# Expert slots in lots of two instead of four, with TensorE's share summed in the lot's own step

## The chip, the core and the metric

The kernel runs on one core of a Trainium2 chip. The metric is device time in microseconds (us); the kernel before takes 4517.83 us, the median of three runs (4513.41 to 4517.97). PE is TensorE, DVE is VectorE, ACT is ScalarE, POOL is GpSimd, SP is SyncE.

## The reference

One layer of a streaming encoder on two groups of tokens (16 meta tokens and a prompt of 1024; 32 new tokens against a cache of 1040), all f32: a projection, two kinds of attention over 8 heads each, gates and two projections, then a product-key mixture of single-neuron experts.

```
n = rms_norm(x); fq,fk,fv,ff,sq,sk,sv,ga,gb = split(n @ w_in)          # D_MODEL = 1024
y_fox = softmax(fq.fk/8 + C[t] - C[s], s <= t) @ fv                    # forgetting attention
y_sb  = (sigmoid(z) * prod_{s<j<t}(1 - sigmoid(z_tj)), s < t) @ sv     # stick breaking, in log space
h = x + (sigmoid(ga) * (y_fox @ w_o_fox) + sigmoid(gb) * (y_sb @ w_o_sb)) @ w_out

def peer_ffn(xt):                                  # xt = rms_norm(h)
    q = (xt @ w_peer_q)                            # 8 heads x 2 halves x 128
    v1,i1 = top_k(q[:,:,0] @ sub_keys_1.T, 16); v2,i2 = top_k(q[:,:,1] @ sub_keys_2.T, 16)
    sc,ci = top_k(all 16*16 sums v1+v2, 16)
    eidx  = i1[ci // 16] * 128 + i2[ci % 16]       # one of 16384 experts
    g     = softmax(sc)                            # 8 heads x 16 = 128 experts a token
    act   = gelu(einsum('thkd,td->thk', expert_u[eidx], xt))
    return einsum('thk,thkd->td', g * act, expert_v[eidx])
out = h + peer_ffn(rms_norm(h))
```

The key and value rows and the log-forget rows are outputs too.

## The kernel before, in words

`project` makes all projections and stores queries, keys and gates to DRAM. `stream` does the rest. The 1072 tokens are nine tiles of up to 128 (tile 8 holds the 32 samples), taken in five waves: tile 0; 1 and 2; 3 and 4; 5 and 6; 7 and 8. A wave is an **attention** of 32 steps, one unit (head, tile, kind) each with the kinds fox and stick breaking (SB) in turn, and then a **merge** of 28 steps: outputs, y 0, y 1, merged, h 0, h 1, norm, turned, eight "queries", two "halves", ten "experts". At the end of the merge it is known which 128 experts each token of the wave needs.

An expert **slot** is one expert for each of 128 tokens: GpSimd gathers 128 rows of 8 KB (`expert_uv`, u and v side by side, 1 MiB) by an indirect DMA into one of NU = 9 buffers `uv` (`gather`, line 776). There are 1056 slots: 128 for each of tiles 0 to 7 and 32 packed ones for the samples. While wave g does attention and merge, the slots of wave g-1's tiles are worked off beside it, spread evenly over the 60 steps by `Plan.lots`; the slots of tiles 7 and 8 remain for a tail, `Plan.rest`. What is done with a **lot** of LOT slots:

- DVE `dot(b)`: for each slot the product of u and the normed row, summed (line 1249), into `dots`.
- ACT `gelus(b)`: the gelu of the lot's dots (line 1100).
- DVE `weigh(b)`: times the gate weights (line 1260); for the slots with `on_dve` also `held += w * v` (line 1273; 1271 for a tile's first slot).
- ACT `diagonals(b)`: for each other slot a 128x128 diagonal matrix of its weights (line 1093), ND = 4 buffers `diag`.
- PE `background(b)`: diagonal times v, 4 matmul records a slot, summed in PSUM `pv` (line 869).

A buffer is gathered into anew once `held` or `pv` has taken its v. `close(t)` adds both sums into the output tile.

The order on each engine is the order of the code; engines are tied by semaphores alone. In attention step s, PE does `values(s-2)` (line 851), `turn(s-1)` (839), `scores(s+2)` (822, 826) and then its lots (`beside`). DVE does `invert(s-1)`, `exponents(s+1)` and then, for each lot, `dot` and `weigh`. ACT does `magnitudes(s+1)` (1043 to 1047; SB only), `turn_out(s-1)` (1071), `probabilities(s)` (1055 or 1059), `take_output(s-2)` (1082), its lots, and loads the exponential's table (1130); the gelu's table is loaded ahead of the first gelu of a step. In a merge step each engine does the step's own work and then its lots. PE's and ACT's part of the sums runs one lot behind: beside lot b stand `diagonals(b-1)` (in `ahead`, before the step's gelu) and `background(b-1)`.

Most steps of waves 2 to 4 have one lot of four, and every second step of wave 1.

Of the kernel before, what the change touches and what calls it, by code (L numbers as in the profile page):

```python
# [44 lines left out]
NK = 128  # L45
# [1 line left out]
PAIRS = HEADS // 2  # L47
PW = 2 * DH

LOT = 4  # L50
NU = 9
ND = 4
LOTS = NK // LOT
# [391 lines left out]
class Plan:  # L445
# [54 lines left out]
        self.rest = range(self.tiles[-1][0] * LOTS, ALL_SLOTS // LOT)  # L500

    def on_dve(self, k):
        j = k % NK
        return j % LOT == 0 or (j % LOT == 1 and j // LOT % 2 == 1)


def merge_steps(tiles):
# [25 lines left out]
def stream(nc, io, dram, keep, consts):  # L533


    plan = Plan()
# [6 lines left out]
    with ExitStack() as ctx:  # L543
# [142 lines left out]
        with nc.Block() as block:  # L686
# [123 lines left out]
            def _(pe):  # L810
# [45 lines left out]
                def background(b):  # L856

                    t = tile_of(b * LOT)
                    for k in range(b * LOT, (b + 1) * LOT):
                        if plan.on_dve(k):  # L860
                            continue
                        n = pe_slots[k]
                        first, last = pe_slots[t * NK], pe_slots[slots_to(t)] - 1
                        if n == first and t:
                            pe.wait_ge(ended, t)
                        pe.wait_ge(uv_in[k % NU], 16 * (k // NU + 1))
                        pe.wait_ge(diag_made, n + 1)
                        for c in range(2):
                            mm = nc.tensor.matmul(pv[:, c * BANK:(c + 1) * BANK], diag[n % ND][:],  # L869
                                                  uv[k % NU][:, 1, c * BANK:(c + 1) * BANK], start=n == first, stop=n == last)  # L870
                        mm.then_inc(valued, 1)
# [8 lines left out]

                def beside(step):
                    for b in plan.lots.get(step, ()):
                        if b:
                            background(b - 1)

                def attend(g):
                    n0, units = plan.first[g], plan.end[g] - plan.first[g]
# [132 lines left out]
                    attend(g)  # L1020
                    merge(g)
                for b in plan.rest:
                    background(b - 1)
                background(plan.rest[-1])
                fold()

            @block.scalar
            def _(act):
                step = Chain(act, act_step)
# [69 lines left out]
                        act.wait_ge(weighted, b - 1)  # L1099
                    nc.scalar.activation(gel[b % 2][:], dots[b % 2][:], ACT.Gelu).then_inc(gelu, 1)  # L1100

                def ahead(step):
                    for b in list(plan.lots.get(step, ()))[:1]:
                        if b:
                            diagonals(b - 1)

                def behind(step):
                    for i, b in enumerate(plan.lots.get(step, ())):
                        if i:
                            diagonals(b - 1)  # L1110
                        gelus(b)

                def attend(g):
                    n0, units = plan.first[g], plan.end[g] - plan.first[g]
                    nc.scalar.preload_act_table_set("natural_log_exp_and_others")
                    for s in range(-2, units + 2):
                        inside = 0 <= s < units
                        if 0 <= s + 1 < units:
                            magnitudes(n0 + s + 1)
                        if 0 < s <= units:  # L1120
                            turn_out(n0 + s - 1)
                        if inside:
                            probabilities(n0 + s)
                            ahead(("attend", g, s))
                        if s >= 2:
                            take_output(n0 + s - 2)
                        if inside:
                            behind(("attend", g, s))
                            if plan.lots.get(("attend", g, s), ()):
                                nc.scalar.preload_act_table_set("natural_log_exp_and_others")  # L1130

                def merge(g):
# [41 lines left out]
                                             ACT.Copy).then_inc(q_out, 1)  # L1174

                    for s, step in enumerate(merge_steps(tiles)):
                        ahead(("merge", g, s))
                        if step[0] == "outputs":
                            take_outputs()
                        elif step[0] == "merged":  # L1180
                            take_merged()
                        elif step[0] == "norm":
                            norm()
                        elif step[0] == "turned":
                            take_normed()
                        elif step[0] == "queries":
                            take_queries(step[1])
                        elif step[0] == "experts" and step[2] == EXPERT_PARTS - 2:
                            t = tiles[step[1]]
                            r = query_rows(t)  # L1190
                            act.wait_ge(shifted, t + 1)
                            nc.scalar.activation(ex[0:r], ex[0:r], ACT.Exp).then_inc(expd, 1)
                        behind(("merge", g, s))

                for g in range(len(WAVES)):
                    attend(g)
                    merge(g)
                for b in plan.rest:
                    diagonals(b - 1)
                    gelus(b)  # L1200
                diagonals(plan.rest[-1])

            @block.vector
            def _(dve):
                step = Chain(dve, dve_step)
# [46 lines left out]
                def weigh(b):  # L1252
# [6 lines left out]
                        dve.wait_ge(summed, dve_slots[(b - 1) * LOT])  # L1259
                    nc.vector.tensor_tensor(w[:], gel[b % 2][:], lot_gates(b), ALU.mult).then_inc(weighted, 1)  # L1260
                    dve.wait_ge(weighted, b + 1)
                    if b * LOT - t * NK == LOT and t:
                        close(t - 1)
                    for k in range(b * LOT, (b + 1) * LOT):
                        if not plan.on_dve(k):
# [280 lines left out]
```

## Time and profile before

| | |
|---|---|
| three runs | 4517.97, 4517.83, 4513.41 us |
| profiled execution, its own time | 4516.97 us |
| its span | 4515.2 us |
| mean granted clock of TensorE | 0.841 of full speed |
| busy: PE, DVE, ACT, POOL | 74%, 61%, 27%, 32% |
| DMA moved | 1331.91 MB, 294 GB/s over the span |

The stages begin and end at these times of the span: projections and wave 0 to 959 us; wave 1's attention to 1198, its merge to 1504; wave 2's attention to 1908, merge to 2310; wave 3's attention to 2732, merge to 3133; wave 4's attention to 3664, merge to 4058; the tail, 457 us, to the end. A merge begins with line 913, and an attention just behind the last line 1377 of the merge ahead of it. PE's busy time counts pipelined matmuls, and their ends are modelled. A wait is put down to what came last; `arena` is one large tensor that holds all attention and merge tiles, so a row is told by its line.

### The profile page before, as it was taken

Reading aid. Unit: us, or ns where it says so; the run is one execution under the profiler, and the core shown is the slowest. Engines: PE = TensorE matmul, PEld = TensorE weight load, DVE = VectorE, ACT = ScalarE, POOL = GpSimd, SP = SyncE. Lnnn points to the kernel's source line nnn. Section 1 sums busy time; section 2 is a strip of 40 time slices with the busy share of each in tenths; the row PEclk is TensorE's granted clock in tenths of the full one; section 3 lists DMA queues with packets and bytes.
Section 4 is the critical chain, followed back from the end, with each engine's and each line's share of the span. In section 5 each row is a group of like instructions: output and inputs, shape, how many; then the busy total and the mean of one; then the engine's idle time right before and its main releaser. Section 6 shows DMA issues by size and latency. Waiting matters only on the chain.

```text
span 4515.2 us, 32805 instructions
## 1 busy us (share of the span) xinstructions
PE 3340.2 (74%) x10062; PEld 1694.6 (38%) x10062; DVE 2758.0 (61%) x5414; ACT 1212.7 (27%) x2631; POOL 1455.5 (32%) x1213
## 2 busy tenths in 40 slices
PE   6799997739894688789458888865767678645564
PEld 4344443524452244436124444532433334312221
DVE  1200001167559887757988784799767666996665
ACT  1111101225310355411136551111545421110110
POOL 0111001013222344333434442443323334444553
PEclk9999998767897788889779889987887789877787
DMA  3122111449986799999899999988888799979997
GB/s 124 55 77 93 63 67 35 173 163 363 358 303 233 288 411 398 372 378 386 327 347 398 395 372 366 392 345 328 329 314 334 282 374 378 385 296 376 420 420 283
DMA packets 251084, 1331.91 MB, mean 295 GB/s; under 512 B 29880, under 2 KB 73144, under 8 KB 104448
## 3 DMA queue, kind: packets, MB, share of 16 engines
q0 software_dynamic: 163232, 1142.47, 63.7%
q1 hardware_dynamic: 87680, 187.35, 11.6%
q8 instruction: 83, 1.36, 0.1%
q14 instruction: 89, 0.73, 0.0%
HBM read 1294.07 MB, written 35.10 MB: 294 GB/s over the span
## 4 chain that ended last, share of the span: by engine, by line
DVE 25%; PE 24%; DMA 15%; ACT 7%; issue 7%; SPq 3%; POOL 1%; ACTq 0%; DVEq 0%; POOLq 0%
PE pv L869 11%; DMA uv<-expert_uv,rows_u 10%; DVE uv L1249 10%; PE pb L978 4%; SPq L700 3%; PE pb L951 3%; DVE held L1273 2%; PE pb L926 2%; DMA arena<-w_stream 2%; PE pb L851 2%; DMA arena<-out_sv_p 2%; PE pb L822 1%; POOL uv L776 1%; DMA uv<-expert_uv,rows_pk 1%; DVE arena L1319 1%
## 5 line engine op out<-in xcount | busy, mean ns | idle before, releaser
L776 POOL DMA_INDIRECT uv<-expert_uv,rows_u x1024 | 1319.9, 1289 | 2298.2 <-PE pv L869 1379.8
L869 PE MATMUL pv<-uv,diag 128*128 128x512 f32 x2640 | 1515.7, 732 | 721.8 <-ACT diag L1093 639.0
L1249 DVE CUSTOM_DVE_ANT_0 uv<-uv,nr 128x1024 f32<-128x1024 f32 x1056 | 1244.1, 1220 | 311.6 <-DMA uv<-expert_uv,rows_u 271.9
L869 PEld LDWEIGHTS pv<-uv,diag 128*128 128x128 f32 x2640 | 604.2, 238 | 1523.4 <-issue 1438.0
L248 PE MATMUL ps<-win,xg 128*128 128x512 f32 (+1 forms) x1440 | 630.6, 596 | 0.0
L1100 ACT ACTIVATE gel<-dots 128x4 f32<-128x4 f32 x264 | 54.2, 205 | 1885.6 <-DVE dots L1249 1885.5
L1273 DVE SCALAR_TENSOR_TENSOR held<-uv,wgt,held 128x1024 f32<-128x1024 f32 x387 | 497.3, 1285 | 13.7 <-DVE wgt L1260 0.3
L822 PE MATMUL pb<-arena 64*128 64x512 f32 (+6 forms) x544 | 247.0, 564 | 197.7 <-DMA arena<-out_sv_p 118.9
L248 PEld LDWEIGHTS ps<-win,xg 128*128 128x128 f32 (+1 forms) x1440 | 260.9, 184 | 342.8 <-issue 342.5
L372 DVE TENSOR_SCALAR ffz<-ffz 128x72 f32<-128x72 f32 x1 | 0.2, 198 | 502.6 <-ACT ffa L314 502.6
L851 PEld LDWEIGHTS pb<-arena 128*128 128x128 f32 (+3 forms) x1728 | 210.9, 181 | 95.7 <-issue 64.7
L851 PE MATMUL pb<-arena 128*128 128x64 f32 (+3 forms) x1728 | 224.4, 272 | 22.2 <-ACT o L1082 19.8
L978 PE MATMUL pb<-arena 128*128 128x256 f32 (+2 forms) x1280 | 236.9, 344 | 1.1 <-ACT arena L1165 1.1
L1093 ACT ACTIVATE diag<-ident,wgt 128x128 f32<-128x128 f32 x660 | 220.5, 389 | 59.8 <-DVE wgt L1260 32.4
L304 ACT ACTIVATE stage<-ps,rstd 128x512 f32<-128x512 f32 (+1 forms) x90 | 61.8, 687 | 610.5 <-PE ps L248 610.5
L978 PEld LDWEIGHTS pb<-arena 128*128 128x128 f32 x1280 | 212.0, 192 | 34.0 <-issue 13.9
L822 PEld LDWEIGHTS pb<-arena 64*128 64x128 f32 (+1 forms) x544 | 90.8, 197 | 303.2 <-DMA arena<-out_sv_p 108.6
L1239 DVE SCALAR_TENSOR_TENSOR arena<-arena 128x272 f32<-128x272 f32 (+5 forms) x72 | 59.8, 831 | 179.6 <-ACT arena L1047 163.5
L1071 ACT ACTIVATE arena<-pb 128x512 f32<-128x512 f32 (+2 forms) x224 | 94.2, 453 | 277.9 <-PE pb L839 252.2
L1100 ACT ACT_TABLE_LOAD x129 | 165.5, 1283 | 2.3
L839 PE MATMUL pb<-ident,arena 128*128 128x128 f32 (+3 forms) x864 | 129.0, 281 | 44.5 <-ACT arena L1071 41.6
L926 PE MATMUL pb<-arena 128*128 128x512 f32 (+1 forms) x288 | 135.3, 627 | 17.5 <-DMA arena<-w_stream 15.2
(163 smaller groups left out, 2612.6 us busy)
## 6 DMA issues: line engine op xcount, KB each, us to landing
arena<-w_stream SPq DMA_DIRECT2D x80, 1024.0 KB
win<-w_main SPq DMA_DIRECT2D x10, 2048.0 KB, 8.8
uv<-expert_uv,rows_u POOLq DMA_INDIRECT x1024
scratch_gates<-stage POOLq DMA_DIRECT2D x32, 256.0 KB, 2.3
arena<-scratch_gates SPq DMA_DIRECT2D x8, 1024.0 KB, 20.5
xg<-x_t SPq DMA_DIRECT2D x8, 536.0 KB, 7.5
arena<-scratch_c_p SPq DMA_DIRECT2D x8, 520.0 KB
xr<-x SPq DMA_DIRECT2D x8, 512.0 KB, 4.3
```

The source lines that it names most:

```text
L248: mm = nc.tensor.matmul(ps[n % NPS][0:rows_of(t), :], xg[:, k, t * P:t * P + rows_of(t)], win[:, c % 2, k, :], start=k == 0, stop=k == KD - 1)
L700: here = lambda dst, src: sp.dma_start(dst, src).then_inc(pair_in[b], 16)
L776: pool.indirect_dma_start(out=uv[k % NU][:].rearrange("p a n -> p (a n)"), out_offset=None, in_=io["expert_uv"][:, :], in_offset=bass.Indi ...
L822: mm = nc.tensor.matmul(pb[0:r, m % 3, 0:c1 - c0], qt[k][pair % 2][half, tj * P:tj * P + r], kt[k][pair % 2][half, c0:c1], start=True, sto ...
L851: mm = nc.tensor.matmul(po[0:r], probt[n % 2][0:w, slot, 0:r], vt[k][pair % 2][0:w, slot, hh * DH:(hh + 1) * DH], start=j == 0, stop=j == ...
L869: mm = nc.tensor.matmul(pv[:, c * BANK:(c + 1) * BANK], diag[n % ND][:], uv[k % NU][:, 1, c * BANK:(c + 1) * BANK], start=n == first, stop ...
L926: mm = nc.tensor.matmul(pb[0:r, ti * 2 + k, :], ot[:, k * 4 + f, ti * P:ti * P + r], wring[n % NW][:, f * BANK:(f + 1) * BANK], start=f == ...
L978: mm = nc.tensor.matmul(pb[:, 4 + h % 2, half * 2 * P:half * 2 * P + width], wring[n % NW][:, (f * 2 + half) * P:(f * 2 + half + 1) * P], ...
L1093: nc.scalar.activation(diag[n % ND][:], ident[:], ACT.Copy, scale=wgt[b % 2][:, k % LOT:k % LOT + 1]).then_inc(diag_made, 1)
L1100: nc.scalar.activation(gel[b % 2][:], dots[b % 2][:], ACT.Gelu).then_inc(gelu, 1)
L1249: nc.vector.tensor_tensor_reduce(out=u, in0=u, in1=row[:], scale=1.0, scalar=0.0, op0=ALU.mult, op1=ALU.add, accum_out=dots[b % 2][:, k % ...
L1273: nc.vector.scalar_tensor_tensor(out=held[t % 2][:], in0=v, scalar=w[:, k % LOT:k % LOT + 1], in1=held[t % 2][:], op0=ALU.mult, op1=ALU.ad ...
```

## The change

LOT goes from 4 to 2, so 264 lots become 528, two in most steps of waves 2 to 4 and one in each step of wave 1 (the 896 slots beside the waves and the 160 of the tail stay). DVE still sums three slots of eight into `held`: 0, 3 and 6 of eight instead of 0, 4 and 5, which puts one, one, none and one of them in four successive lots. `background` and `diagonals` of a lot move into the lot's own step: PE does `background(b)` where it did `background(b-1)`, and ACT does `diagonals(b)` right behind `gelus(b)`. `close(t-1)` moves from the second lot of tile t to its first. GpSimd's `store_tile` and `load_tile`, counted in lots, come at slots 10 and 24 of a tile instead of 20 and 48.

```diff
-LOT = 4
+LOT = 2
@@ Plan.on_dve
-        j = k % NK
-        return j % LOT == 0 or (j % LOT == 1 and j // LOT % 2 == 1)
+        return k % 8 in (0, 3, 6)
@@ tensor: beside
                     for b in plan.lots.get(step, ()):
-                        if b:
-                            background(b - 1)
+                        background(b)
@@ scalar
-                def ahead(step):
-                    for b in list(plan.lots.get(step, ()))[:1]:
-                        if b:
-                            diagonals(b - 1)
-
-                def behind(step):
-                    for i, b in enumerate(plan.lots.get(step, ())):
-                        if i:
-                            diagonals(b - 1)
+                def beside(step):
+                    for b in plan.lots.get(step, ()):
                         gelus(b)
+                        diagonals(b)
@@ scalar: attend
                             probabilities(n0 + s)
-                            ahead(("attend", g, s))
                         if s >= 2:
                             take_output(n0 + s - 2)
                         if inside:
-                            behind(("attend", g, s))
+                            beside(("attend", g, s))
@@ scalar: merge
-                        ahead(("merge", g, s))
...
-                        behind(("merge", g, s))
+                        beside(("merge", g, s))
@@ vector: weigh
-                    if b * LOT - t * NK == LOT and t:
+                    if b * LOT == t * NK and t:
                         close(t - 1)
```

The tail's loops on PE and ACT change in the same way. Line numbers shift by one to twelve: 869 is 868 after, 1093 is 1090, 1100 is 1097.

ScalarE, two attention steps of wave 3, before. Gelu of a lot, table of the exponential, the next step's `turn_out` and `probabilities`, and only then the diagonals of that lot (`wgt0` belongs to `gel0`):

```order
L1100 ACTIVATE gel0<-dots0 128x4
L1130 ACT_TABLE_LOAD
L1071 ACTIVATE arena<-pb 128x512
L1071 ACTIVATE arena<-pb 128x384
L1073 ACTIVATE arena<-pb 16x128
L1059 ACTIVATE arena<-arena 128x912
L1093 ACTIVATE diag1<-ident,wgt0 128x128
L1093 ACTIVATE diag2<-ident,wgt0 128x128
L1093 ACTIVATE diag3<-ident,wgt0 128x128
L1082 ACTIVATE o10<-pb 128x64
L1100 ACT_TABLE_LOAD
L1100 ACTIVATE gel1<-dots1 128x4
```

The same place after:

```order
L1097 ACTIVATE gel1<-dots1 128x2
L1090 ACTIVATE diag2<-ident,wgt1 128x128
L1120 ACT_TABLE_LOAD
L1068 ACTIVATE arena<-pb 128x512
L1068 ACTIVATE arena<-pb 128x384
L1070 ACTIVATE arena<-pb 16x128
L1056 ACTIVATE arena<-arena 128x912
L1079 ACTIVATE o10<-pb 128x64
L1097 ACT_TABLE_LOAD
L1097 ACTIVATE gel0<-dots0 128x2
L1090 ACTIVATE diag3<-ident,wgt0 128x128
L1090 ACTIVATE diag0<-ident,wgt0 128x128
```

Each diagonal now stands directly behind its own gelu and ahead of the table load. Between the last gelu of a step and the first of the next, ACT waits for PE once, in `turn_out` (1071, 1068 after).

TensorE, the first "queries" steps of wave 2's merge, before (L978 is a step's queries, L991 the scores of the head ahead, `uv` the slot's buffer):

```order
L978 MATMUL pb<-arena 128x256 x16
L869 MATMUL pv<-uv6,diag3 128x512 x2
L869 MATMUL pv<-uv7,diag0 128x512 x2
L978 MATMUL pb<-arena 128x256 x16
L991 MATMUL pb<-skt,arena 128x128 x4
```

And after:

```order
L976 MATMUL pb<-arena 128x256 x16
L868 MATMUL pv<-uv1,diag2 128x512 x2
L868 MATMUL pv<-uv3,diag3 128x512 x2
L868 MATMUL pv<-uv4,diag0 128x512 x2
L976 MATMUL pb<-arena 128x256 x16
L989 MATMUL pb<-skt,arena 128x128 x4
```

In the same place between two queries stand sums of slots that lie four and more further on in the ring of nine: those whose dots VectorE does in this very step.

ScalarE in the same steps, before (L1173 copies the step's queries out of PSUM):

```order
L1173 ACTIVATE arena<-pb 128x512 [waits q_ready]
L1100 ACTIVATE gel<-dots 128x4 [waits weighted,dotted]
L1093 ACTIVATE diag<-ident,wgt 128x128 [waits valued,weighted]
L1093 ACTIVATE diag<-ident,wgt 128x128 [waits valued] x2
L1173 ACTIVATE arena<-pb 128x512 [waits q_ready]
```

And after:

```order
L1163 ACTIVATE arena<-pb 128x512 [waits q_ready]
L1097 ACTIVATE gel<-dots 128x2 [waits weighted,dotted]
L1090 ACTIVATE diag<-ident,wgt 128x128 [waits valued,weighted]
L1097 ACTIVATE gel<-dots 128x2 [waits weighted,dotted]
L1090 ACTIVATE diag<-ident,wgt 128x128 [waits valued,weighted]
L1090 ACTIVATE diag<-ident,wgt 128x128 [waits valued]
L1163 ACTIVATE arena<-pb 128x512 [waits q_ready]
```

The copy of the queries, which waits for PE, stands ahead of the step's gelus as before; two gelus and their diagonals now follow it.

## Rows read from the trace of the kernel before

**Rows 1.** Windows by stage: each engine's busy us (instructions), then clock, DMA share, GB/s.

```profile
959.00:1198.00 239.00, 196.11 (x592) 99.90 (x592) 159.81 (x274) 124.06 (x298) 72.36 (x73) 0.73 0.89 340
1504.00:1908.00 404.00, 318.73 (x1045) 167.25 (x1046) 315.37 (x487) 210.93 (x442) 173.54 (x140) 0.83 0.95 381
2310.00:2732.00 422.00, 342.20 (x1233) 185.88 (x1234) 345.39 (x496) 240.35 (x462) 180.36 (x144) 0.88 0.96 380
3133.00:3664.00 531.00, 378.86 (x1502) 191.96 (x1503) 368.87 (x512) 256.22 (x508) 172.89 (x144) 0.79 0.84 322
```

**Rows 2.** A wait over the whole execution: us in total, times, longest us.

```profile
DVE uv L1249 <- DMA uv<-expert_uv,rows_u: 271.9, 166, 14.5
```

**Rows 3.** The same wait in waves 2, 3 and 4's attentions and the tail.

```profile
DVE uv L1249 <- DMA uv<-expert_uv,rows_u: 37.1, 25, 5.3
...
DVE uv L1249 <- DMA uv<-expert_uv,rows_u: 17.9, 11, 5.3
...
DVE uv L1249 <- DMA uv<-expert_uv,rows_u: 58.9, 16, 14.5
...
DVE uv L1249 <- DMA uv<-expert_uv,rows_u: 100.9, 82, 6.3
```

**Rows 4.** Timeline of one pair of attention steps, wave 3: start us, busy us, [idle before].

```profile
2542.98 0.21 ACT L1100 ACTIVATE gel<-dots 128x4 f32<-128x4 f32 x1 [2.77 <-DVE dots L1249]
2543.41 1.28 DVE L1273 SCALAR_TENSOR_TENSOR held<-uv,wgt,held 128x1024 f32<-128x1024 f32 x1
2548.39 1.11 DVE L1239 SCALAR_TENSOR_TENSOR arena<-arena 128x912 f32<-128x912 f32 x1 [3.70 <-ACT arena L1047]
2552.65 1.22 DVE L1249 CUSTOM_DVE_ANT_0 uv<-uv,nr 128x1024 f32<-128x1024 f32 x1
2557.35 0.21 ACT L1100 ACTIVATE gel<-dots 128x4 f32<-128x4 f32 x1 [4.68 <-DVE dots L1249]
2557.66 1.81 PE L851 MATMUL pb<-arena 128*128 128x64 f32 x14
2560.15 0.98 ACT L1071 ACTIVATE arena<-pb 128x512 f32<-128x512 f32 x2 [1.29 <-PE pb L839]
2560.31 0.15 DVE L1219 RECIPROCAL stat<-stat 128x1 f32<-128x1 f32 x1
2562.55 3.67 PE L869 MATMUL pv<-uv,diag 128*128 128x512 f32 x8 [0.39 <-ACT diag L1093]
2562.82 1.28 ACT L1100 ACT_TABLE_LOAD   x1
2567.90 1.23 DVE L1249 CUSTOM_DVE_ANT_0 uv<-uv,nr 128x1024 f32<-128x1024 f32 x1 [1.94 <-DMA uv<-expert_uv,rows_u]
2569.17 0.20 ACT L1100 ACTIVATE gel<-dots 128x4 f32<-128x4 f32 x1 [5.07 <-DVE dots L1249]
```

**Rows 5.** Timeline of ScalarE in the tail: two gelus, two lots apart.

```profile
4279.85 0.20 ACT L1100 ACTIVATE gel<-dots 128x4 f32<-128x4 f32 x1 [8.55 <-DVE dots L1249]
...
4299.80 0.21 ACT L1100 ACTIVATE gel<-dots 128x4 f32<-128x4 f32 x1 [8.54 <-DVE dots L1249]
```

**Rows 6.** The page: one of the costliest groups of instructions.

```profile
L1093 ACT ACTIVATE diag<-ident,wgt 128x128 f32<-128x128 f32 x660 | 220.5, 389 | 59.8 <-DVE wgt L1260 32.4
```

**Rows 7.** Timeline of wave 2's merge.

```profile
1973.66 13.90 PE L951 MATMUL pb<-arena 128*128 128x512 f32 x32
...
2030.35 0.21 ACT L1100 ACTIVATE gel<-dots 128x4 f32<-128x4 f32 x1 [0.86 <-DVE dots L1249]
2045.64 7.07 PE L978 MATMUL pb<-arena 128*128 128x256 f32 x32
2066.14 0.89 DVE L1315 MAX8 arena<-pb 128x8 f32<-128x128 f32 x4 [6.82 <-PE pb L991]
...
2071.16 1.23 DVE L1249 CUSTOM_DVE_ANT_0 uv<-uv,nr 128x1024 f32<-128x1024 f32 x1 [0.18 <-DVE arena L1327]
...
2150.49 0.21 ACT L1100 ACTIVATE gel<-dots 128x4 f32<-128x4 f32 x1 [9.29 <-DVE dots L1249]
```

More of the change, by code:

```diff
@@ L1022, in _ @@
                 for b in plan.rest:
-                    background(b - 1)
-                background(plan.rest[-1])
+                    background(b)
                 fold()
@@ L1198, in _ @@
                 for b in plan.rest:
-                    diagonals(b - 1)
                     gelus(b)
-                diagonals(plan.rest[-1])
+                    diagonals(b)
             @block.vector
```

## The prediction, made before the changed kernel had run

> **What bounds the kernel now.** I read the windows by stage first, then the waits, then one pair of attention steps and one merge in the timeline. The windows [rows 1] show that no engine is full beside the waves: VectorE is busy 315 of 404 us and 345 of 422 us in the attentions of waves 2 and 3. The DMA engines are the fullest: 0.95 and 0.96 of the time there, 0.84 in wave 4's attention. So two things stand close together, VectorE's own chain and the gathers. The waits weigh them: VectorE waits for a gathered slot 272 us in all [rows 2], 37, 18 and 59 us of them in the attentions of waves 2 to 4 and 101 in the tail [rows 3], so about 170 us lie beside the waves.
>
> The pair of steps shows VectorE's chain [rows 4]. Between the last gelus of two steps lie 14.37 us (2542.98 to 2557.35, a step with SB exponents) and 11.82 us (to 2569.17, a fox step, with 1.94 us of waiting for a gather in it). Without that wait the pair takes 24.25 us. Wave 3's attention has 16 pairs and two lots more (7 us each: four dots 4.70, 1.5 sums of 1.28, 0.43): 16 x 24.25 + 14 = 402 us, and with its gather waits (18 us, [rows 3]) 420, where the stage has 422. So this reading accounts for the stage.
>
> The tail is the gathers': two lots later is 19.95 us later [rows 5], eight slots of 1 MiB, 420 GB/s.
>
> **The change, part by part.**
>
> *Round trips.* VectorE ends a lot's dots, waits for the gelu and weighs: 0.43 us from the gelu's start to the first sum (2542.98 to 2543.41, [rows 4]). 264 lots more, of them 224 beside the waves: 96 us there. In the tail eight slots cost VectorE 9.4 us of dots (2 x 4.70), 3.8 us of sums and now 4 x 0.43: 14.9 us, under the gathers' 19.95; PE's five slots are 9.2 us, 18.4 at half clock. So the tail stays at 0. Were the gathers infinitely fast it would cost 1 us a lot pair, no more. The number of `held` sums stays three of eight.
>
> *SB magnitudes.* Behind the last gelu of a step ACT now first waits for the weights and makes 1.25 diagonals of 0.39 us [rows 6]: it gets to the table load 0.7 us later, at T+0.92 (T is the gelu's start). VectorE sits waiting there already (3.70 us, [rows 4]), so it is all on the path.
>
> *The new loop through PE.* This is the largest term. PE's lots stand ahead of the next step's `values` and `turn`, and they now need diagonals of this step's last dots. Queued behind the waiting sum are `values`, `turn` and `scores`. ACT's `turn_out` waits for `turn`, behind it stand `probabilities`, `take_output`, the table load and the next step's first gelu, and VectorE waits for that. Before, PE's sums were ready long ago and the first gelu came after four dots; now it comes after two.
> Fox step: diagonal done T+0.8; 1.25 slots at 1.84 us (3.67 for two, [rows 4]) T+3.1; from the start of `values` (2557.66) to `turn_out` (2560.15) 2.5, T+5.6; from there to the table load (2562.82) 2.67 less the diagonals 0.8, T+7.5; load 1.28, gelu at T+8.8. VectorE: 0.43, 0.75 sums 0.96, exponents 2.2 (2560.31 to 2569.17 less 1.94 and 4.70), two dots 2.4: ready at T+6.0. It waits 2.8 us. Then the second lot: 0.43 + 0.96 + 2.4 = 3.8, T+12.6. Before: 9.88.
> SB step: exponents start T+5.41+0.7, take 4.26 (2548.39 to 2552.65), two dots 2.4: T+12.8; ACT is free at about T+9.6, so no wait. Second lot: T+16.6. Before: 14.37.
> The pair is 29.2 us, 4.95 more, at full clock. At half clock PE's part doubles (4.8 more in the fox step, 0.9 in the SB step). PE stood at half clock a quarter of wave 3's attention (clock 0.88, [rows 1]); since it now waits more, I take 40%: 2.2 us a pair.
> Wave 3's attention: 16 x 31.4 + 4 lots x 3.8 = 517, +95. Wave 2's has smaller tiles: 404 less 37 of gather waits [rows 3], + 16 x (4.5 + 2.2): 474, +70. Wave 4's: 80 + 35, less part of its 59 us of gather waits [rows 3], which come with late loads of keys (clock 0.79, DMA 0.84): +75. Wave 1's has one lot a step and short tiles; its first gelu is its only one, the loop through PE is about 6.6 us in a fox step against a present pair of 13, and its clock is 0.73: +60. Sum of attentions: +300.
>
> *Merge.* In a queries step ACT's copy of the queries stands ahead of the gelus and PE's queries stand behind the lots of the step before. So a step is a chain: T+3.1, queries 7.07 [rows 7], copy 0.6, gelu, second lot 3.8: 14.6 us. In three of the eight VectorE also takes the best halves of scores made behind these very queries: scores 1.0, picking 5.0 (2066.14 to 2071.16), dots 2.4: 22.4 us. 5 x 14.6 + 3 x 22.4 + 3.8 = 144 us, against 120 (gelus at 2030.35 and 2150.49, eight steps): +24, and +15 for half clock in part. In y 1, h 0, h 1 and turned, PE's block (13.90 us for two weight chunks, [rows 7]) ran beside VectorE's lot (7 us); now it starts behind it: 3 + 9 + 7 + 8 = +27, the 3 because a weight chunk is awaited there anyway. The expert steps: 13 lots x 0.43, and a few us of gather waits that go: 0. A merge costs +65; wave 1's with half the lots +40, wave 4's with a small second tile +55. Sum: +225.
>
> *Earlier buffers, `close`, stores.* A slot's buffer comes free a step sooner, which removes gather waits; that is in the sums above. `close` and the stores move by a few slots with PE's last sum just done: between -2 and +3 us a tile, taken as 0.
>
> Sum: 4516.97 + 300 + 225 = 5042 us; the profiled execution is 0.9 us off the median. Bounds: with the full clock everywhere each attention is 35 us less and each merge 15 (some 60 + 35 + 40 + 25 and 165), about +325; at half clock throughout, +1130 (below).
>
> **Rivals.**
> *The ring decides, faster.* The gathers take over 0.9 of the time and GpSimd waits for buffers; sums in the own step free five of eight buffers a step earlier. If ACT and PE keep up, 170 us of VectorE's waits go and 96 us of round trips come: 4443 us. Against it: VectorE, not the gather, is late in the worked pair (1.94 of 26.2 us). The Trainium skill, Perfetto Trace Analysis, Identifying the Most-Contended Engine, says that the same gap repeating can mean too few buffers, which speaks for this rival; the trace has such gaps, but small ones. 7%.
> *Only the round trips, about as before.* The loop through PE has slack I don't see: 96 + 64 SB steps x 0.7 = 141, less some 100 of gather waits: 4560 us. It needs PE's sums to be ready inside 2 us, which two dots don't give. 8%, a quarter of it within 0.2%.
> *The clock falls.* PE now idles between short pieces in every step. In wave 1, where it is busy 196 of 239 us, the clock is only 0.73, against 0.88 in wave 3 [rows 1]. If it stays at 1.2 GHz, attention pairs get 5.7 more instead of 2.2 and the PE blocks of a merge double (queries 75, the rest 55): attentions 510, merges 620, 5650 us. 11%, and its neighbourhood is why the range reaches above.
> The Trainium skill, TensorE: Matmul & The Clock Gate, HAM oscillation, says that waits between batches of matmuls put the array back to 1.2 GHz, batch after batch. By that rule the last rival would hold in every step. The trace agrees in part: 0.73 and 0.79 where PE waits for others, never a stage at 0.5.
>
> **The numbers.** The forecast's case has 74%; its own spread is about 200 us to both sides, since one late microsecond a step is 240 us over four waves. Range 4840 to 5300: it leaves out the first two rivals, the third in full, and little of the forecast's. A measurement of this kernel tells 0.2% (9 us) from no change. Faster 0.07, within 0.2% 0.02, slower 0.91.
>
> **What would show it.** In the attentions, gelu to gelu near 13 and 17 us, VectorE waiting for ACT's gelu (line 1097) in fox steps, some 3 us each, hundreds in all; waits for gathers beside the waves near zero; DMA share there near 0.8; wave 3's attention above 480 us. In the merges, VectorE waiting for gelus through the queries, eight steps in about 145 to 160 us. The tail unchanged at 457 us within 10. The forecast is wrong if VectorE's waits for gelus stay near 0.4 us a lot, or if gather waits remain.

## The result, and the profile after

| | before | after |
|---|---|---|
| median (lowest to highest of 4 runs), us | 4517.90 (4513.41 to 4521.27) | 5064.23 (5056.67 to 5064.42) |
| ratio, 95% interval | | 1.1206, 1.1186 to 1.1225 |
| span of the profiled execution, us | 4515.2 | 5062.5 |
| mean granted clock of TensorE | 0.841 | 0.809 |

The change costs 546 us; 5042 was predicted. Stage by stage (lengths in us, from the profiled executions; the stages are bounded as before):

| | start | att 1 | merge 1 | att 2 | merge 2 | att 3 | merge 3 | att 4 | merge 4 | tail |
|---|---|---|---|---|---|---|---|---|---|---|
| before | 959 | 239 | 306 | 404 | 402 | 422 | 401 | 532 | 393 | 457 |
| after | 964 | 333 | 373 | 466 | 477 | 510 | 473 | 587 | 452 | 428 |
| difference | +5 | +94 | +67 | +62 | +75 | +88 | +72 | +55 | +59 | -29 |

The windows of the four attentions, cut within some us of these bounds, columns as in [rows 1]:

```profile
963.00:1297.00 334.00, 230.81 (x601) 118.10 (x601) 165.86 (x296) 171.67 (x348) 79.72 (x76) 0.67 0.70 257
...
1672.00:2135.00 463.00, 346.92 (x1054) 172.55 (x1052) 314.80 (x512) 226.14 (x475) 166.56 (x143) 0.80 0.88 334
...
2613.00:3122.00 509.00, 372.87 (x1236) 192.37 (x1235) 345.94 (x523) 254.97 (x494) 171.08 (x145) 0.83 0.84 316
...
3596.00:4182.00 586.00, 410.70 (x1508) 199.08 (x1506) 368.83 (x539) 269.93 (x542) 163.91 (x145) 0.76 0.78 293
```

VectorE's work is the same (345.94 us busy in wave 3, 345.39 before), yet the stage is 88 us longer. The DMA share fell from 0.96 to 0.84, the clock from 0.88 to 0.83. So every engine stands idle more. The waits over the whole execution say for what (total, times, longest):

```profile
DVE wgt L1248 <- ACT gel L1097: 630.9, 528, 15.2
...
DVE arena L1227 <- ACT arena L1044: 249.3, 67, 6.6
DVE arena L1391 <- PE pb L924: 152.3, 18, 22.2
DVE arena L1405 <- PE pb L949: 147.7, 18, 16.4
DVE arena L1303 <- PE pb L989: 128.3, 16, 17.3
...
DVE uv L1237 <- DMA uv<-expert_uv,rows_u: 78.3, 76, 2.3
```

In the kernel before, the gathers' wait was 271.9 us [rows 2], and the two waits for ScalarE stood at:

```profile
DVE arena L1239 <- ACT arena L1047: 163.5, 62, 4.3
...
DVE wgt L1260 <- ACT gel L1100: 99.6, 262, 7.2
```

The three for PE's weight chunks and scores (lines 924, 949 and 989 after) were 90.0, 114.1 and 61.9 us. VectorE traded its waits for gathers for waits on its own results coming back. The 78.3 us of waits for gathers that are left all lie in the tail.

One fox step of wave 3 shows the loop, with the rows that close the SB step behind it. Columns are start, busy, instruction, and the idle time before it with its releaser; compare [rows 4].

```profile
2851.74 0.20 ACT L1097 ACTIVATE gel<-dots 128x2 f32<-128x2 f32 x1 [1.72 <-DVE dots L1237]
...
2852.18 0.40 ACT L1090 ACTIVATE diag<-ident,wgt 128x128 f32<-128x128 f32 x1 [0.23 <-DVE wgt L1248]
...
2855.10 1.81 PE L850 MATMUL pb<-arena 128*128 128x64 f32 x14
...
2857.59 0.98 ACT L1068 ACTIVATE arena<-pb 128x512 f32<-128x512 f32 x2 [3.71 <-PE pb L838]
...
2859.68 1.28 ACT L1097 ACT_TABLE_LOAD   x1
2860.97 0.20 ACT L1097 ACTIVATE gel<-dots 128x2 f32<-128x2 f32 x1
2861.21 0.16 DVE L1248 TENSOR_TENSOR wgt<-gel,gw 128x2 f32<-128x2 f32 x1 [3.33 <-ACT gel L1097]
...
2865.01 0.20 ACT L1097 ACTIVATE gel<-dots 128x2 f32<-128x2 f32 x1 [3.21 <-DVE dots L1237]
...
2865.99 2.84 PE L868 MATMUL pv<-uv,diag 128*128 128x512 f32 x4 [2.09 <-ACT diag L1090]
...
2870.63 0.98 DVE L1227 SCALAR_TENSOR_TENSOR arena<-arena 128x784 f32<-128x784 f32 x1 [3.90 <-ACT arena L1044]
...
2879.61 0.20 ACT L1097 ACTIVATE gel<-dots 128x2 f32<-128x2 f32 x1 [1.72 <-DVE dots L1237]
```

T, the start of the SB step's last gelu, is 2851.74. The diagonal is done at T+0.84, PE comes to `values` at T+3.36, `turn_out` starts at T+5.85, the table load at T+7.94, the first gelu at T+9.23. It has no idle time ahead of it: ACT was late, and VectorE had sat 3.33 us. The second gelu follows at T+13.27. Before, a fox step took 9.88 us without its gather wait.

The merge of wave 2, in its queries:

```profile
2288.37 0.20 ACT L1097 ACTIVATE gel<-dots 128x2 f32<-128x2 f32 x1 [3.21 <-DVE dots L1237]
...
2289.35 3.75 PE L868 MATMUL pv<-uv,diag 128*128 128x512 f32 x4 [1.61 <-ACT diag L1090]
...
2300.30 0.60 ACT L1163 ACTIVATE arena<-pb 128x512 f32<-128x512 f32 x1 [11.09 <-PE pb L976]
2300.79 0.20 ACT L1097 ACTIVATE gel<-dots 128x2 f32<-128x2 f32 x1
...
2301.76 1.95 PE L868 MATMUL pv<-uv,diag 128*128 128x512 f32 x4 [1.50 <-ACT diag L1090]
...
2444.58 0.20 ACT L1097 ACTIVATE gel<-dots 128x2 f32<-128x2 f32 x1 [3.21 <-DVE dots L1237]
```

Each step is the chain sum, queries, copy, gelu, and again. From the last gelu ahead of the queries (2288.37) to the last in them (2444.58) lie 156.2 us, 120 before [rows 7]. The same four matmuls of one slot take 3.75 us at one place and 1.95 at the other, a ratio of 1.9, though PE had stood for about as long right ahead of them (1.61 and 1.50 us): these short sums run now at the lower, now at the upper of the two clock levels (1.2 and 2.4 GHz; the granted clock is 0.50 in the window of the first and 1.00 in that of the second). Ahead of the slow one PE had been working in pieces of 1.0 to 3.7 us, ahead of the fast one in the queries' block of 7.4. Over the execution the sums' line shows what that adds:

```profile
L868 PE MATMUL pv<-uv,diag 128*128 128x512 f32 x2640 | 1739.5, 810 | 1193.7 <-ACT diag L1090 1131.0
```

Before, the same 2640 matmuls had 1515.7 us and waited 639.0 us for diagonals.

In the tail, four lots of two are as long as two of four were [rows 5]:

```profile
4830.21 0.20 ACT L1097 ACTIVATE gel<-dots 128x2 f32<-128x2 f32 x1 [4.15 <-DVE dots L1237]
...
4850.17 0.20 ACT L1097 ACTIVATE gel<-dots 128x2 f32<-128x2 f32 x1 [4.15 <-DVE dots L1237]
```

19.96 us for eight slots, 19.95 before: the pace is still the gathers'. Most of the tail's 29 us lie in two places. One is where a tile is closed, in the kernel before:

```profile
4088.98 0.21 ACT L1100 ACTIVATE gel<-dots 128x4 f32<-128x4 f32 x1 [10.06 <-DVE dots L1249]
...
4091.95 11.42 PE L869 MATMUL pv<-uv,diag 128*128 128x512 f32 x20 [19.80 <-DVE hb L1283]
...
4103.03 1.23 DVE L1249 CUSTOM_DVE_ANT_0 uv<-uv,nr 128x1024 f32<-128x1024 f32 x1 [6.33 <-DMA uv<-expert_uv,rows_u]
...
4107.21 0.20 ACT L1100 ACTIVATE gel<-dots 128x4 f32<-128x4 f32 x1 [11.05 <-DVE dots L1249]
```

PE may sum nothing of the new tile until `close` has read the old tile's sum (19.80 us of standing), so its buffers are not freed, and VectorE then waits for a gather: 18.2 us for four slots, where the pace is 10.0. The tail has two such places, 18.2 and 19.2 us; after the change they take 11.2 and 12.3, 14 us less. At the end, 23.3 us pass from the last gelu to the end of the span before and 13.2 after: 3.4 us of the difference lie ahead of the last `held` and `pv` being added, and 6.6 in GpSimd's closing DRAIN, which takes 9.37 us before and 2.75 after. The 5 us that are left I have not placed.

### The profile page after: what moved, and what is told of

It is laid out like the page before. It is cut to its first block, busy times and chain, and to the rows that moved or that the text cites. A ratio compares the mean times of both kernels' runs of the same rounds, so it can differ in the third digit from the quotient of the medians.

```text
span 5062.5 us, 34412 instructions
## 1 busy us (share of the span) xinstructions
PE 3570.5 (71%) x10062; PEld 1736.1 (34%) x10062; DVE 2799.9 (55%) x5678; ACT 1348.0 (27%) x2925; POOL 1363.4 (27%) x1213
## 4 chain that ended last, share of the span: by engine, by line
PE 29%; DVE 26%; ACT 11%; issue 9%; DMA 8%; SPq 2%; another core or an unknown queue 0%; POOL 0%; ACTq 0%; DVEq 0%
PE pv L868 14%; DVE uv L1237 11%; PE pb L976 5%; DMA uv<-expert_uv,rows_u 4%; PE pb L850 3%; PE pb L924 3%; PE pb L949 2%; ACT L1097 2%; ACT gel L1097 2%; SPq L699 2%; DVE arena L1228 1%; DVE wgt L1248 1%; ACT diag L1090 1%; DVE held L1261 1%; DMA uv<-expert_uv,rows_pk 1%
## 5 line engine op out<-in xcount | busy, mean ns | idle before, releaser
L868 PE MATMUL pv<-uv,diag 128*128 128x512 f32 x2640 | 1739.5, 810 | 1193.7 <-ACT diag L1090 1131.0
L775 POOL DMA_INDIRECT uv<-expert_uv,rows_u x1024 | 1230.9, 1202 | 2944.3 <-PE pv L868 1729.1
L868 PEld LDWEIGHTS pv<-uv,diag 128*128 128x128 f32 x2640 | 623.2, 253 | 2163.4 <-issue 2100.7
L1237 DVE CUSTOM_DVE_ANT_0 uv<-uv,nr 128x1024 f32<-128x1024 f32 x1056 | 1255.0, 1220 | 110.7 <-DMA uv<-expert_uv,rows_u 78.3
L1097 ACT ACTIVATE gel<-dots 128x2 f32<-128x2 f32 x528 | 107.1, 203 | 1895.9 <-DVE dots L1237 1895.0
L1248 DVE TENSOR_TENSOR wgt<-gel,gw 128x2 f32<-128x2 f32 x512 | 82.5, 161 | 626.6 <-ACT gel L1097 626.6
L1090 ACT ACTIVATE diag<-ident,wgt 128x128 f32<-128x128 f32 x660 | 250.6, 398 | 120.9 <-DVE wgt L1248 120.0
L850 PEld LDWEIGHTS pb<-arena 128*128 128x128 f32 (+3 forms) x1728 | 227.7, 192 | 102.9 <-issue 81.0
L850 PE MATMUL pb<-arena 128*128 128x64 f32 (+3 forms) x1728 | 235.6, 282 | 8.3 <-ACT o L1079 8.3
```

The source lines that it names most:

```text
L775: pool.indirect_dma_start(out=uv[k % NU][:].rearrange("p a n -> p (a n)"), out_offset=None, in_=io["expert_uv"][:, :], in_offset=bass.Indi ...
L850: mm = nc.tensor.matmul(po[0:r], probt[n % 2][0:w, slot, 0:r], vt[k][pair % 2][0:w, slot, hh * DH:(hh + 1) * DH], start=j == 0, stop=j == ...
L1090: nc.scalar.activation(diag[n % ND][:], ident[:], ACT.Copy, scale=wgt[b % 2][:, k % LOT:k % LOT + 1]).then_inc(diag_made, 1)
L1237: nc.vector.tensor_tensor_reduce(out=u, in0=u, in1=row[:], scale=1.0, scalar=0.0, op0=ALU.mult, op1=ALU.add, accum_out=dots[b % 2][:, k % ...
```

## The experiments

Theory A: the cost is PE's sums standing in the lot's own step. Theory B: it is the size of the lots. The change does both, so I ran the square of the two. All four corners have VectorE's slots at 0, 3 and 6, which the kernel before has not; what that pattern does is asked further down (e5, e6, e11, e12).

**e1_lot4_own_step**, the changed kernel with lots of four:

```diff
-LOT = 2
+LOT = 4
```

> Lots of four, but PE's sums and ACT's diagonals in the lot's own step as in the changed kernel (DVE slots 0, 3, 6 of eight). Theory A, the loop through PE in the own step costs the time: the loop stays, but four dots hide part of it. Fox step: diagonals T+0.8, 2.5 sums 4.6, values to turn_out 2.5, to the table load 1.9, load 1.3: first gelu T+11.1 against dots ready at T+9.3, 1.8 us of wait (more at half clock); SB step +1.0 for the diagonals; merges +40 each (PE's blocks start behind VectorE's lot, queries 135 against 120 us). About 4517 + 4 x 30 + 4 x 40 = 4800 us, range 4720 to 4900. Theory B, the smaller lots' round trips cost the time: within 30 us of 4517, as the lots are of four.

5014.76 us (5009.86 to 5018.29), 1.1095 (1.1068 to 1.1122) of before. Nearly all of the loss is there without the small lots, so B falls. A's own number was 215 us too low, and the time lies outside its range of 4720 to 4900. With one gelu a step all 2.5 sums stand behind it:

```profile
2805.47 0.20 ACT L1097 ACTIVATE gel<-dots 128x4 f32<-128x4 f32 x1
2805.71 0.16 DVE L1248 TENSOR_TENSOR wgt<-gel,gw 128x4 f32<-128x4 f32 x1 [3.84 <-ACT gel L1097]
...
2806.45 5.37 PE L868 MATMUL pv<-uv,diag 128*128 128x512 f32 x8 [2.35 <-ACT diag L1090]
...
2811.66 2.03 PE L850 MATMUL pb<-arena 128*128 128x64 f32 x16
...
2820.80 7.08 PE L868 MATMUL pv<-uv,diag 128*128 128x512 f32 x12 [4.20 <-ACT diag L1090]
```

Two slots take 5.37 us, against 3.67 at the full clock [rows 4]; `values` starts 6.2 us behind the gelu instead of 3.4. Lots of two start half of the sums beside the second lot's dots, and so give part of the loss back.

**e2_lot2_pe_later** and **e3_lot4_pe_later**, the changed kernel with PE's sums of a step one step later, in lots of two and of four (six `diag` buffers instead of four; a tile is closed behind the next step's first dots; that part of the edit is left out here):

```diff
-ND = 4
+ND = 6
@@ tensor
+                owed = []
                 def beside(step):
-                    for b in plan.lots.get(step, ()):
+                    for b in owed:
                         background(b)
+                    owed[:] = plan.lots.get(step, ())
```

> Lots of two with the diagonals made right behind the gelu as in the changed kernel, but PE sums a whole step's lots one step later (ND = 6, close one step later to match). Only PE's place differs. Theory A: the fox step's wait for the gelu goes (first gelu at dots ready, T+6.0), the merges fall back to about before; left are 224 round trips of 0.43 us (96) and 0.7 us in 64 SB steps (45), less gather waits that go (60 to 100), tail up to 29 shorter: about 4560 us, range 4500 to 4640. Theory B: about as changed, 5000 to 5064.

> The same with lots of four: diagonals right behind the gelu, PE's sums one step later, the tail in its own step. Theory A: no loop through PE, no further round trips; diagonals ready early so that PE's sums start with its step and buffers come free earlier than before; +0.7 to 1.0 us in 64 SB steps (up to 64), less gather waits (up to 100) and tail: 4450 to 4540 us. Theory B: the same, since the lots are of four. It tells how much an earlier release of buffers is worth.

e2: 4622.57 us, 1.0225 (1.0200 to 1.0249), within its range. e3: 4579.33 us, 1.0130 (1.0106 to 1.0153), above its 4450 to 4540: VectorE still waits 294.4 us for gathers, where fewer waits were expected. e6 below shows that 54 us of it are the pattern of VectorE's slots. The square, medians in us:

| | own step | a step later | what the own step costs |
|---|---|---|---|
| lots of two | 5064.23 | 4622.57 | 442 |
| lots of four | 5014.76 | 4579.33 | 435 |
| what lots of two cost | 49 | 43 | |

With this pattern of slots the two effects add, and one is nine times the other. The two columns also differ in the number of `diag` buffers. That is no cause: with four of them ScalarE waits for a free one 0.9 us in all in the changed kernel and 4.9 in e1. With lots of two the tail is 15 and 16 us shorter, so beside the waves they cost 64 and 59 us. e2's waits have the loop gone and part of the gathers' waits back:

```profile
DVE arena L1232 <- ACT arena L1049: 268.2, 70, 6.6
DVE wgt L1255 <- ACT gel L1102: 236.8, 519, 11.4
DVE uv L1242 <- DMA uv<-expert_uv,rows_u: 178.5, 129, 7.6
```

The wait for a gelu falls from 630.9 to 236.8 us. The wait for magnitudes stays (268.2), so it does not belong to PE's sums; e2 keeps ACT's diagonals ahead of the table load.

**e4_lot2_lag**, the kernel before with lots of two and slots 0, 3 and 6, its lag of one lot kept:

```diff
-LOT = 4
+LOT = 2
@@ Plan.on_dve
+        return k % 8 in (0, 3, 6)
```

> The kernel before with LOT = 2 and DVE slots 0, 3, 6 of eight, nothing else: diagonals and PE's sums stay one lot behind, which is now half a step. PE waits in a step for the diagonals of the step's first lot only, 3.8 us earlier than in the changed kernel. Theory A: fox step's gelu ready at T+5.0, inside the dots' T+6.0, so no wait at full clock; 96 us of round trips, +10 a merge, less gather waits: 4595 us, range 4530 to 4700. Theory B: 5000 or more, since the lot size is what costs.

4685.10 us (4680.86 to 4689.56), 1.0367 (1.0342 to 1.0391), within its range. A lag of one lot is half a step here: the sum of a step's first lot is due in the same step. That is 62 us more than a whole step's lag (e2), and 379 less than none. The length of the lag decides, in steps and not in lots.

**e5_before_036**, the kernel before with VectorE's slots 0, 3 and 6 and nothing else; **e6_lot4_later_045**, e3 with slots 0, 4 and 5:

```diff
@@ e5, Plan.on_dve
-        return j % LOT == 0 or (j % LOT == 1 and j // LOT % 2 == 1)
+        return k % 8 in (0, 3, 6)
@@ e6, Plan.on_dve
-        return k % 8 in (0, 3, 6)
+        return k % 8 in (0, 4, 5)
```

> The kernel before with one edit: VectorE sums slots 0, 3 and 6 of eight instead of 0, 4 and 5. Lots, lag and step order stay. Gathers are issued in slot order, so a buffer that VectorE has freed is of no use while an earlier slot of the same lot waits for PE. Theory C: with 0, 4, 5 slots 4 and 5 go out together with 1 to 3, with 0, 3, 6 the gather stands at slot 4 for a step: more gather waits, +20 to +50 us, 4540 to 4570. Rival: the pattern is nothing, within 9 us of 4518, and the 61 us by which the lots of four with PE a step later are behind the kernel before come from the diagonals ahead of the table load alone.

> Lots of four with PE a step later (4579 us) with VectorE's slots back at 0, 4 and 5 of eight. Theory C: 20 to 50 us faster, 4530 to 4560; what stays above 4518 is the 0.7 to 1 us in 64 SB steps less the tail's gain of 13. Rival (pattern is nothing): 4579 again.

e5: 4616.57 us (4602.73 to 4629.80), 1.0220 (1.0196 to 1.0244). e6: 4525.43 us (4505.85 to 4537.55, ten runs), 1.0010 (0.9996 to 1.0025). Both differences have the expected sign and are larger than the 20 to 50 us that were put. With lots of four, which three slots of eight VectorE sums is worth 99 and 54 us. GpSimd's waits for a free buffer show how, e5's first and e6's below:

```profile
POOL uv L775 <- PE pv L868: 1915.1, 448, 30.4
...
POOL uv L775 <- DVE held L1272: 149.4, 48, 13.4
```

```profile
POOL uv L775 <- PE pv L868: 1140.9, 462, 24.3
POOL uv L775 <- DVE held L1266: 789.2, 167, 21.3
```

Buffers are gathered into in order, and in e5 it is PE that frees the one GpSimd stands at nearly every time. VectorE's waits for gathers rise from 271.9 to 346.9 us, 75 of the 99. e6 also says that with lots of four the lag by a step is about as good as the lag by a lot: with the old slots it is the kernel before within 0.25%, its tail 18 us shorter and the attentions of waves 3 and 4 16 and 29 us longer. So the way from the kernel before to the changed one can be walked in four runs: a step's lag 8 us (e6), the pattern 54 (e3), the own step 435 (e1), lots of two 49.

**e11_after_045** and **e12_lot2_later_045**, the changed kernel and e2 with slots 0, 4 and 5:

```diff
-        return k % 8 in (0, 3, 6)
+        return k % 8 in (0, 4, 5)
```

> The changed kernel with VectorE's slots back at 0, 4 and 5 of eight, nothing else. The ring has slack in the changed kernel (seven buffers cost nothing), so the order in which buffers come free should not matter: 5064 within 25 us. If the pattern costs by itself, as the 99 us in the kernel before could be read: 4960 to 5010.

> Lots of two with PE a step later (4622 us) with VectorE's slots back at 0, 4 and 5. The ring binds here, so the pattern should be worth something, as with lots of four (54 us): 4560 to 4600. Less the 4525 of lots of four in the same order this gives the price of the smaller lot by itself, 96 us of round trips less the tail's 15 by my working. If nothing changes, 4622, the pattern matters with lots of four only.

e11: 5199.44 us (5194.69 to 5215.26), 1.1517 (1.1485 to 1.1548), 135 us slower than the changed kernel, where no difference was expected. e12: 4659.59 us (4654.54 to 4669.86), 1.0322 (1.0297 to 1.0347), 37 slower than e2, where faster was expected. Both expectations are wrong. For e11 the trace shows why. Four successive lots give PE 1, 2, 0 and 2 slots by 0, 4, 5, and 1, 1, 2 and 1 by 0, 3, 6. My reading is that the step's last lot counts, since its sums hold up the next step's `values`. Of the 128 attention steps, counted in the timeline of ScalarE, 70 have two sums there (24 in the changed kernel), 33 one (104), 24 none and one three. Steps with none do not win back what steps with two lose: in wave 3, the 17 steps that follow two sums took 17.2 us on the mean (gelu to gelu), the 14 that follow one or none 15.0, and the changed kernel's 31 steps 15.1. A step of wave 3 that ends with two sums, and the fox step behind it:

```profile
2913.36 0.20 ACT L1097 ACTIVATE gel<-dots 128x2 f32<-128x2 f32 x1 [5.20 <-DVE dots L1237]
...
2914.34 3.67 PE L868 MATMUL pv<-uv,diag 128*128 128x512 f32 x8 [2.84 <-ACT diag L1090]
...
2917.85 1.81 PE L850 MATMUL pb<-arena 128*128 128x64 f32 x14
...
2920.34 0.98 ACT L1068 ACTIVATE arena<-pb 128x512 f32<-128x512 f32 x2 [4.55 <-PE pb L838]
...
2923.72 0.20 ACT L1097 ACTIVATE gel<-dots 128x2 f32<-128x2 f32 x1
2923.96 0.16 DVE L1248 TENSOR_TENSOR wgt<-gel,gw 128x2 f32<-128x2 f32 x1 [5.61 <-ACT gel L1097]
```

The first gelu comes at T+10.36 instead of T+9.23, and VectorE waits 5.61 us instead of 3.33. Wave 3's attention is 550 us instead of 510. Its waits for gelus are 104.6 us instead of 77.6, and those for magnitudes 68.5 instead of 55.7: together the 40 us. e12's 37 us I cannot place: its stages are each 0 to 7 us longer. The two runs also give the square's prices with the other pattern:

| | slots 0, 3, 6 | slots 0, 4, 5 |
|---|---|---|
| lots of four, a step later | 4579.33 (e3) | 4525.43 (e6) |
| lots of two, a step later | 4622.57 (e2) | 4659.59 (e12) |
| lots of two, own step | 5064.23 | 5199.44 (e11) |
| what the own step costs, lots of two | 442 | 540 |
| what lots of two cost, a step later | 43 | 134 |

So the own step is the larger cost with either pattern, but neither price stands by itself. The 134 us were expected as 81. Lots of four in their own step with slots 0, 4, 5 were not run.

**e8_after_nu7** and **e9_before_nu7**, the changed kernel and the kernel before with seven slot buffers instead of nine:

```diff
-NU = 9
+NU = 7
```

> The changed kernel with seven gather buffers instead of nine. Its VectorE waits for no gather beside the waves, so the ring should have slack there: within 60 us of 5064. If the ring still bounds it, +150 or more, as in the kernel before with seven.

> The kernel before with seven gather buffers instead of nine. A lot of four needs four buffers and the lot behind holds two or three, so one or none is gathered ahead: every step waits for a gather of 2.5 us or more, 200 to 400 us more than 4518. If the gathers' bandwidth alone bounds it, under 50 us more.

e8: 5062.64 us (two runs, 5059.51 and 5065.76), 1.1214 (1.1173 to 1.1255): nothing. e9: 4804.92 us (4799.63 and 4810.21), 1.0643 (1.0598 to 1.0688): 290 us, and VectorE's waits for gathers go from 271.9 to 622.2 us. Both came as expected. The ring has no two buffers to spare in the kernel before and has them in the changed one. The own step frees buffers early, as the first rival had it, and the waits for gathers did go; but the steps are also longer, which gives the gathers more time, and the runs do not part the two. Whatever the early buffers are worth, the waits that the own step brings are dearer.

**e7_tail_own**, the kernel before with only the tail's sums in the lot's own place (and a tile closed in the first lot there); **e10_diag_after_mag**, e7 with the attentions' `ahead` moved up between `magnitudes` and `turn_out`:

```diff
@@ e7, scalar and tensor, the tail
+                diagonals(plan.rest[0] - 1)
                 for b in plan.rest:
-                    diagonals(b - 1)
                     gelus(b)
-                diagonals(plan.rest[-1])
+                    diagonals(b)
...
+                background(plan.rest[0] - 1)
                 for b in plan.rest:
-                    background(b - 1)
-                background(plan.rest[-1])
+                    background(b)
@@ e10, scalar: attend
                             magnitudes(n0 + s + 1)
+                        if inside:
+                            ahead(("attend", g, s))
...
                             probabilities(n0 + s)
-                            ahead(("attend", g, s))
```

> The kernel before, but in the tail (behind the last merge) PE's sums and the diagonals stand in the lot's own step and a tile is closed in its first lot there; lots of four throughout. Theory: the tail's gain of the changed kernel (457 to 428 us) comes in part from this: the lots of four with own-step tail took 444. About 4505 us (4500 to 4512). If the gain is the smaller lot's alone: 4518.

> The same as the last (own-step tail), and in the attentions the diagonals of the lot behind move from after probabilities to between magnitudes and turn_out, so that they delay no SB exponents and PE has them 2 to 3 us earlier. Buffers come free earlier at no cost on VectorE's chain if turn_out isn't late: gather waits in the attentions (about 115 us) fall, 4440 to 4500 us. If turn_out and so the gelu come late instead: 4510 to 4560.

e7: 4502.18 us (4499.27 to 4504.11), 0.9955 (0.9938 to 0.9971); its tail is 440 us instead of 457 and its other stages are within 5 us of before. The two lots in which a tile is closed take 9.9 and 10.0 us instead of 18.2 and 19.2, which is the 17 us: the old tile's last sums are done ahead of the tail's next lot, and `close` comes one lot earlier. e10: 4497.13 us (4484.95 to 4505.07), 0.9938 (0.9914 to 0.9962): PE waits for diagonals 569.2 us instead of e7's 636.2, but the waits for gathers, which were to fall, are 255.1 us against 252.6, and the gain over e7 is inside the spread of the runs. Both are faster than the kernel before. The tail has no attention work behind the gelu, so there the own step costs nothing.

## Why the prediction was right, step by step

- **The loop through PE, the largest term: right.** Fox step: diagonal T+0.8 (measured 0.84), end of the sums T+3.1 (`values` at 3.36), `turn_out` T+5.6 (5.85), table load T+7.5 (7.94), gelu T+8.8 (9.23), wait 2.8 (3.33), second gelu T+12.6 at full clock (13.27). Wave 3's attention was put at 517 us and came at 510. By the square the own step costs 442 us. The prediction's sum of 525 less 96 of round trips leaves 429 for the loop and what hangs on it. That the two are so near is in part luck: with slots 0, 4, 5, which the prediction would have priced alike, the same step costs 540.
- **Round trips: neither confirmed nor refuted.** 96 us were put beside the waves. e2 less e3 and the change less e1 show 43 and 49 us in all, 59 and 64 beside the waves, but e12 less e6 shows 134. Waits for gathers change with the lots too (294.4 us in e3, 178.5 in e2), so no run has the 0.43 us a lot alone.
- **SB magnitudes: right in kind; the size is not shown.** VectorE's waits for them rose by 86 us where 45 were put. But a wait's total is no cost by itself: with smaller lots VectorE has less left to sum behind the last gelu and comes to the wait earlier. The steps as a whole fit. The worked SB step, at 912 columns, was put at 16.6 us; the one shown is 784 wide and took 14.60, so it neither confirms nor refutes the term.
- **Attentions: +299 measured, +300 predicted, not by its parts.** +94, +62, +88, +55 against +60, +70, +95, +75. That the sum is right to 1 us is luck: wave 1 is 34 us above its figure and waves 2 to 4 together 35 below. Wave 1's waits for gelus rose from 4.6 to 96.5 us, and its clock fell to 0.67, from 0.73.
- **Merges: the term that was mis-sized, +273 against +225.** Queries of wave 2: 156.2 us against 144 at full clock and 159 with the clock's part, so that step held. PE's blocks of weight chunks: VectorE's waits for lines 924 and 949 rose by 96 us in four merges, where 27 a merge were put. Of the 48 us that are missing, 27 lie in wave 1's merge, which was put at +40 because it has half the lots. It cost +67: its waits for gelus rose by 48 us, wave 2's by 53, so half the lots did not halve the waits.
- **Tail: put at 0, measured -29.** The pace argument held (19.96 against 19.95 us), but 428 us is outside the prediction's own sign, 457 within 10. The step that failed is `close`, taken as 0: in the tail it held up PE and the gathers for 8 and 9 us at two tiles, and the earlier `close` gives 14 of them back. 10 more lie behind the last gelu. Lots of two alone give 429 us (e4), own place alone 440 (e7) to 444 (e1), both 428.
- **The pattern of VectorE's slots was not priced at all**, beyond keeping their number. It is worth 99 us in the kernel before (e5) and, with the other sign, 135 in the changed one (e11). On the way from before to after over e6, e3 and e1 it is 54 of the 546 us. A forecast that leaves it out and still comes within 21 us owes that in part to the price of the smaller lots, 96 us put and 49 measured on that way.
- **Rivals.** The ring decides: refuted as a gain; gather waits did vanish beside the waves, and e8 and e9 show the slack that came with it. The Trainium skill, Perfetto Trace Analysis, Optimization Strategy (there stands the sentence that this rival names), says that the same gap repeating on the engine that should be saturated can mean too few buffers; in the changed kernel VectorE waits for a gelu in fox steps (3.33 us in the one shown), and it is not for want of slot buffers, since with two fewer e8 takes the same time. Only round trips: refuted by waits of 3.33 us and by e2. The clock falls to 1.2 GHz throughout: refuted by 0.76 to 0.83 in waves 2 to 4, though the direction was right. By 0.67 in wave 1 it came nearest. The Trainium skill, TensorE: Matmul & The Clock Gate, HAM oscillation, has waits between batches put the array back to 1.2 GHz, batch after batch; the rows agree for single blocks (3.75 us and 1.95 us for the same four matmuls, at clocks of 0.50 and 1.00), and no stage as a whole stood at the lower level.

## What to carry to other kernels

In a pipeline of engines that each work in order, count a lag in steps of the slowest chain, and ask of each result what stands in the queue behind the instruction that would wait for it. A sum whose result nobody needs soon belongs behind the work that others wait for, one whole step late, even though it then holds its buffers longer; where nothing else stands in the queue, as in the tail, it can stand at once. Freeing buffers early helps only while the trace shows waits for them; one run with fewer buffers tells (here 290 us against nothing). And a price found in one square holds for what the square kept fixed: change a third thing, here the order in which buffers come free, and measure again (442 us became 540, 43 became 134).

## What the runs showed that was not expected

- Which three slots of eight VectorE takes moves the time by 37 to 135 us with nearly equal busy times (VectorE 2758.0 and 2765.3 us, PE 3340.2 and 3373.7 in the kernel before and e5). The sign went with the size of the lots in all four pairs of runs: 0, 4, 5 is the faster with lots of four, 0, 3, 6 with lots of two.
- PE's short blocks ran at either clock: eight matmuls in 5.37 us or 3.67, one slot's four in 3.75 or 1.95. The wait right ahead does not tell which: e11's eight took 3.67 us behind 2.84 us of standing. The whole clock fell only from 0.841 to 0.809, but the sums' busy time grew by 224 us (1515.7 to 1739.5), part of it on the path.
- With slots 0, 3, 6 the cost of the own step hardly depends on the size of the lots: 442 and 435 us, though the chains differ (1.25 sums behind the last gelu against 2.5, but two gelus a step against one). I have no account of why they come out so close.
- GpSimd's closing DRAIN takes 9.37 us in all the kernels with lots of four and 2.6 to 2.75 in all with lots of two, nine buffers or seven. It lies at the very end of the span, so it is 6.6 us of the time. No run here shows why.
